# Windowed attention in a two-block transformer kernel: values held side by side in the array, results by features

**Profiler page.** The page is one execution under the profiler, slowest core; times in us unless marked ns, Lnnn a source line. Parts: engine busy times, 40 slices in busy tenths (PEclk is TensorE's granted clock), DMA queues, the critical chain, the costliest instruction groups (busy, mean ns, idle before and its releaser), DMA issues.

```text
span 1876.0 us, 24022 instructions
## 1 busy us (share of the span) xinstructions
PE 1836.3 (98%) x9314; PEld 1518.5 (81%) x9314; DVE 1059.8 (56%) x1875; ACT 811.8 (43%) x1598; POOL 227.8 (12%) x299
## 2 busy tenths in 40 slices
PE   7999999999999989999999999999999999999998
PEld 7778898888887878888888787777888988888887
DVE  5455543234436788897879945566545453333434
ACT  5255533232234565574645634444434442232333
POOL 0504000000000024133242330000110000000000
PEclk9999999999999999999999999999999999999999
DMA  7211333322332444444333452223344123222221
GB/s 237 79 57 35 105 124 110 92 90 90 102 98 76 144 122 138 120 132 139 121 123 125 134 204 90 89 95 130 113 146 158 57 74 118 90 90 90 90 90 67
DMA packets 128113, 205.65 MB, mean 110 GB/s; under 512 B 26352, under 2 KB 58288, under 8 KB 127360
## 3 DMA queue, kind: packets, MB, share of 16 engines
q1 hardware_dynamic: 118960, 167.09, 28.4%
q0 software_dynamic: 8464, 34.93, 5.2%
q10 hardware_dynamic: 576, 2.10, 0.3%
HBM read 191.37 MB, written 12.71 MB: 109 GB/s over the span
## 4 chain that ended last, share of the span: by engine, by line
PE 75%; DVE 15%; ACT 5%; issue 3%; POOL 1%; DMA 0%; DVEq 0%; ACTq 0%; POOLq 0%
PE m L1928 12%; PE m L1930 12%; PE m L1929 12%; PE m L1939 8%; PE m L1941 8%; PE m L1940 8%; PE s L2072 4%; DVE lo L1254 3%; PE s L2305 2%; DVE X L1608 2%; DVE X L1597 2%; PE m L2050 2%; PE m L2052 2%; PE m L2051 2%; ACT X L1121 1%
## 5 line engine op out<-in xcount | busy, mean ns | idle before, releaser
L1928 PE MATMUL m<-hH,hi 128*128 128x512 f32 (+1 forms) x1392 | 532.8, 383 | 5.8 <-DVE rl L1362 2.0
L1930 PE MATMUL m<-hH,lo 128*128 128x512 f32 (+1 forms) x1392 | 510.7, 367 | 0.0
L1929 PE MATMUL m<-hL,hi 128*128 128x512 f32 (+1 forms) x1392 | 510.0, 366 | 0.0
L1254 DVE TENSOR_TENSOR lo<-raw,hi 128x1024 fp32r<-128x1024 f32 x299 | 368.7, 1247 | 165.8 <-ACT hi L817 164.9
L817 ACT ACTIVATE hi<-raw 128x1024 fp32r<-128x1024 f32 x299 | 308.9, 1050 | 231.0 <-PE m L1941 127.1
L1928 PEld LDWEIGHTS m<-hH,hi 128*128 128x128 f32 x1392 | 264.4, 190 | 51.2 <-DVE rl L1362 4.5
L1930 PEld LDWEIGHTS m<-hH,lo 128*128 128x128 f32 x1392 | 264.0, 190 | 43.5
L1929 PEld LDWEIGHTS m<-hL,hi 128*128 128x128 f32 x1392 | 264.6, 190 | 40.0 <-issue 1.0
L1939 PE MATMUL m<-hi,hH 128*128 128x512 f32 (+1 forms) x320 | 134.2, 419 | 0.0
L1941 PE MATMUL m<-hi,hL 128*128 128x512 f32 (+1 forms) x320 | 122.7, 383 | 0.0
L1940 PE MATMUL m<-lo,hH 128*128 128x512 f32 (+1 forms) x320 | 122.2, 382 | 0.0
(11 more groups left out here) (311 smaller groups left out, 2870.5 us busy)
## 6 DMA issues: line engine op xcount, KB each, us to landing
raw<-in_w_in_dram SPq DMA_DIRECT2D x72, 512.0 KB, 3.7
raw<-in_w_down_dram SPq DMA_DIRECT2D x54, 512.0 KB, 3.7
hn<-scr_cs_dram POOLq DMA_DIRECT2D x32, 512.0 KB, 4.1
raw<-in_w_up_dram SPq DMA_DIRECT2D x32, 512.0 KB, 4.6
raw<-in_w_gate_dram SPq DMA_DIRECT2D x44, 256.0 KB, 2.9
raw<-in_w_up_dram SPq DMA_DIRECT2D x44, 256.0 KB, 3.1
raw<-in_w_in_dram SPq DMA_DIRECT2D x33, 256.0 KB, 3.0
raw<-in_w_out_dram SPq DMA_DIRECT2D x16, 512.0 KB, 3.7
```

The lines of the kernel that those rows point to most:

```text
L1254: e.tensor_tensor(d, r, h.bitcast(F32), ALU.subtract).then_inc(s_lo, 1)
L1928: e.matmul(bank, wh[:, kk, c], h[:, k, q], start=k == 0, stop=False)
L1929: e.matmul(bank, wh[:, kk, c], l[:, k, q], start=False, stop=False)
L1930: x = e.matmul(bank, wl[:, kk, c], h[:, k, q], start=False, stop=k == kt - 1)
```

**Starting point.**

- time, median of 3 runs: 1876.61 us (1876.45 to 1877.4)
- the profiled execution's own time: 1877.85 us
- its span: 1876.0 us
- TensorE matmuls busy: 1836.3 us, 98%
- VectorE busy: 1059.8 us, 56%
- ScalarE busy: 811.8 us, 43%
- granted TensorE clock, mean: 0.997 of full
- time of the second attention's values product: 1120.5 to 1320.1 us of the span

**Computes.**

```python
def windowed_gqa_sink(q, k, v, sink):
    ...
    s = jnp.einsum('bnqgrd,bnkgd->bngrqk', qb, kw).astype(jnp.float32) * (d ** -0.5) + bias[None]
    sink_f = sink.astype(jnp.float32).reshape(1, 1, kvh, r, 1, 1)
    m = jnp.maximum(jnp.max(s, axis=-1, keepdims=True), sink_f)
    p = jnp.exp(s - m)
    denom = jnp.sum(p, axis=-1, keepdims=True) + jnp.exp(sink_f - m)
    o = jnp.einsum('bngrqk,bnkgd->bnqgrd', (p / denom).astype(v.dtype), vw)
    return o.reshape(b, l, H * d)
...
    merged = (jax.nn.sigmoid(gate_a) * (attn @ w_attn_branch[i])
              + jax.nn.sigmoid(gate_b) * (ssd @ w_ssd_branch[i]))
```

**Patch.** The values product is swapped: the values of two heads are the weights, 64 columns each, in the left and the right half of the array, and the turned exponentials move, 128 columns. The result has the features of the two heads on partitions 0 to 63 and 64 to 127, with tokens along the free axis; four pairs share one bank. So the exponentials are divided by their sums before they are turned (two new multiplications on VectorE), the turns of ATT are gone, and each full bank goes straight to hH and hL (the first two through ATT, now SBUF storage for them alone, as hH is still in use). Turns and products move one slot later. The features are in another order, so `w_attn_branch_2` is loaded in matching rows, in two transfers of 64 partitions for each one before.

```diff
-A2_TURN = [s0("ga2") + s for s in (34, 50, 72, 93)]
-A2T_AT, A2S_AT = when(A2_TURN), when([s + 1 for s in A2_TURN])
+A2C_AT = when([A2_T[4 * i + 3] + 8 for i in range(2)])
+A2S_AT = when([s0("ga2") + 33 + i for i in range(2)] + [A2_T[4 * i + 3] + 8 for i in range(2, 8)])
...
+                    for x, h in enumerate(heads_of(2 * u)):
+                        src = A["w_attn_branch_2"][0][64 * h:64 * h + 128, c:c + 512].rearrange("(k p) n -> p k n", p=64)
+                        e.dma_start(r[64 * x:64 * x + 64, :, :], src).then_inc(s, 16)
...
@@ ScalarE @@
-                for q in A2S_AT.get(g, ()):
-                    for b in range(2):
-                        o.wait_ge(s_atr, 2 * q + b + 1)
-                        o.wait_ge(s_bank, BLK["ga3"].e0 + 4)
-                        dst = hH[:, 4 * b:4 * b + 4, 128 * q:128 * q + 128]
-                        e.activation(dst, side[b][:, :].rearrange("p (k t) -> p k t", k=4), ACT.Copy).then_inc(s_ahi2, 1)
+                for i in A2C_AT.get(g, ()):
+                    o.wait_ge(s_pv2, 4 * i + 4)
...
+                    e.activation(ATT[:, 4 * i:4 * i + 4, :], side[3][:, :].rearrange("p (k t) -> p k t", k=4), ACT.Copy).then_inc(s_a0, 1)
+                for i in A2S_AT.get(g, ()):
+                    q, k = i // 2, slice(4 * (i % 2), 4 * (i % 2) + 4)
+                    o.wait_ge(s_bank, BLK["ga3"].e0 + 4)
+                    if i < 2:
+                        o.wait_ge(s_a0, i + 1)
+                        src = ATT[:, k, :]
+                    else:
+                        o.wait_ge(s_pv2, 4 * i + 4)
+                        src = side[3][:, :].rearrange("p (k t) -> p k t", k=4)
+                    e.activation(hH[:, k, 128 * q:128 * q + 128], src, ACT.Copy).then_inc(s_ahi2, 1)
@@ VectorE @@
-                for p in A2_AT[3].get(g, ()):
+                for p in A2_AT[2].get(g, ()):
...
                     e.reciprocal(st(m + 4, 2), st(m + 4, 2)).then_inc(*o.own())
+                    o.settle()
+                    for x in range(2):
+                        s = SC[2 * (p % 2) + x][:, 0:128 * nk]
+                        e.tensor_scalar(s, s, st(m + 4 + x), None, ALU.mult).then_inc(s_nm2, 1)
+                for p in A2_AT[4].get(g, ()):
+                    f, lo_k, nk = attend2(p)
...
-                    d = r64(ATT[:, p // 8, :])[:, hA:hA + 5:4, :]
-                    e.tensor_tensor(d, r64(side[3][:, 0:128]), bc(st(m + 4, 2), 64), ALU.mult).then_inc(s_h2, 1)
@@ TensorE @@
-                for p in A2_AT[5].get(g, ()):
+                for p in A2_AT[6].get(g, ()):
...
-                    for x in range(2):
-                        kv = heads_of(f)[x] // 4
-                        o.wait_ge(s_cpa2 if x else s_cpd2, p + 1)
-                        for k in range(nk):
-                            y = e.matmul(side[3][:, 64 * x:64 * x + 64], PTB[2 * (p % 2) + x][:, 128 * k:128 * k + 128], V2[:, lo_k + k, 64 * kv:64 * kv + 64],
-                                         start=k == 0, stop=k == nk - 1)
+                    o.wait_ge(s_cpd2, p + 1)
+                    o.wait_ge(s_cpa2, p + 1)
+
+                    for k in range(nk):
+                        for x in range(2):
+                            kv = heads_of(f)[x] // 4
+                            y = e.matmul(side[3][64 * x:64 * x + 64, 128 * (f % 4):128 * (f % 4) + 128], V2[:, lo_k + k, 64 * kv:64 * kv + 64],
+                                         PTB[2 * (p % 2) + x][:, 128 * k:128 * k + 128], start=k == 0, stop=k == nk - 1)
                     y.then_inc(s_pv2, 1)
-                    read["side", 3] = (s_h2, p + 1)
-                for q in A2T_AT.get(g, ()):
-                    o.wait_ge(s_h2, 8 * q + 8)
-                    for b in range(2):
-                        claim("side", b)
-                        for k in range(4):
-                            c = 512 * b + 128 * k
-                            x = transpose(side[b][:, 128 * k:128 * k + 128], ATT[:, q, c:c + 128])
-                        x.then_inc(s_atr, 1)
-                        read["side", b] = (s_alo2, 2 * q + b + 1)
+                    if f % 4 == 3:
+                        i = p // 4
+                        read["side", 3] = (s_a0, i + 1) if i < 2 else (s_alo2, i + 1)
```

More of the change, by code:

```diff
@@ L388 @@
 GAIN_BEFORE, GAIN_LANDED = gains()
-PARTS = [1 if b.name == "bc0" and u == 0 else {"gu": 2, "bc": 2}.get(b.name[:2], 4 if b.name in ("ex0", "ex1") else 1) for b in BLOCKS for u in range(b.nu)]
+PARTS = [1 if b.name == "bc0" and u == 0 else {"gu": 2, "bc": 2, "wa": 2}.get(b.name[:2], 4 if b.name in ("ex0", "ex1") else 1) for b in BLOCKS for u in range(b.nu)]
 RAW_LANDED = [16 * sum(PARTS[j % NRAW:j + 1:NRAW]) for j in range(N_UNITS)]
@@ L490, in build @@
         s_xsv, s_xbk, s_q2, s_ga = sem("s_xsv"), sem("s_xbk"), sem("s_q2"), sem("s_ga")
-        s_sc2, s_mx2, s_ex2, s_tr2, s_cpd2, s_cpa2, s_pv2, s_h2 = (sem(f"s_{n}2") for n in ("sc", "mx", "ex", "tr", "cpd", "cpa", "pv", "hout"))
-        s_atr, s_ahi2, s_alo2 = sem("s_atr"), sem("s_ahi2"), sem("s_alo2")
+        s_sc2, s_mx2, s_ex2, s_tr2, s_cpd2, s_cpa2, s_pv2 = (sem(f"s_{n}2") for n in ("sc", "mx", "ex", "tr", "cpd", "cpa", "pv"))
+        s_nm2, s_a0, s_ahi2, s_alo2 = sem("s_nm2"), sem("s_a0"), sem("s_ahi2"), sem("s_alo2")
         s_mg, s_ghi, s_glo = sem("s_mg"), sem("s_ghi"), sem("s_glo")
@@ L583, in build @@
         SIGA, SIGB = XT, LOW
-        ATT = sb("ATT", [128, 4, D], c=P5)
+        ATT = sb("ATT", [128, 4, D], c=P5)[:, 0, :].rearrange("p (k t) -> p k t", k=8)
         SC = [sb(f"SC{i}", [128, 384], c=P5) for i in range(4)]
@@ L712, in load_unit @@
                     e.dma_start(r[:, :, :], rows(scr["ys"], u // 2, 0, 512)).then_inc(s, 16)
-                elif n[:2] in ("wa", "wu"):
+                elif n[:2] == "wa":
                     c = 512 * int(n[2])
-                    w = A["w_attn_branch_2" if n[1] == "a" else "w_out_2"][0]
-                    e.dma_start(r[:, :, :], rows(w, u, c, c + 512)).then_inc(s, 16)
+                    for x, h in enumerate(heads_of(2 * u)):
+                        src = A["w_attn_branch_2"][0][64 * h:64 * h + 128, c:c + 512].rearrange("(k p) n -> p k n", p=64)
+                        e.dma_start(r[64 * x:64 * x + 64, :, :], src).then_inc(s, 16)
+                elif n[:2] == "wu":
+                    c = 512 * int(n[2])
+                    e.dma_start(r[:, :, :], rows(A["w_out_2"][0], u, c, c + 512)).then_inc(s, 16)
                 elif n in ("xk", "xv"):
@@ L1137, in attention @@
             def attention(g):
-                for p in A2_AT[4].get(g, ()):
+                for p in A2_AT[5].get(g, ()):
                     f, lo_k, nk = attend2(p)
@@ L1152, in attention @@
                     e.activation(st(m + 6, 2), st(m + 6, 2), ACT.Exp).then_inc(s_ex2, 1)
-                for q in A2S_AT.get(g, ()):
-                    for b in range(2):
-                        o.wait_ge(s_atr, 2 * q + b + 1)
-                        o.wait_ge(s_bank, BLK["ga3"].e0 + 4)
-                        dst = hH[:, 4 * b:4 * b + 4, 128 * q:128 * q + 128]
-                        e.activation(dst, side[b][:, :].rearrange("p (k t) -> p k t", k=4), ACT.Copy).then_inc(s_ahi2, 1)
+                for i in A2C_AT.get(g, ()):
+                    o.wait_ge(s_pv2, 4 * i + 4)
+                    for f in range(2):
+                        o.wait_ge(s_os[f], 16 * 4)
+                    e.activation(ATT[:, 4 * i:4 * i + 4, :], side[3][:, :].rearrange("p (k t) -> p k t", k=4), ACT.Copy).then_inc(s_a0, 1)
[9 more added lines that the diff above has]
+                    e.activation(hH[:, k, 128 * q:128 * q + 128], src, ACT.Copy).then_inc(s_ahi2, 1)
                 for k in MH_AT.get(g, ()):
@@ L1656, in attention @@
                     e.tensor_scalar(st(m + 2, 2), st(m, 2), -1.0, None, ALU.mult).then_inc(s_mx2, 1)
[L1657 to L1665, removed]
-                    d = r64(ATT[:, p // 8, :])[:, hA:hA + 5:4, :]
-                    e.tensor_tensor(d, r64(side[3][:, 0:128]), bc(st(m + 4, 2), 64), ALU.mult).then_inc(s_h2, 1)
-                for q in A2S_AT.get(g, ()):
-                    for b in range(2):
-                        o.wait_ge(s_ahi2, 2 * q + b + 1)
-                        k, c = slice(4 * b, 4 * b + 4), slice(128 * q, 128 * q + 128)
-                        e.tensor_tensor(hL[:, k, c], side[b][:, :].rearrange("p (k t) -> p k t", k=4), hH[:, k, c].bitcast(F32), ALU.subtract).then_inc(s_alo2, 1)
+                for i in A2S_AT.get(g, ()):
+                    q, k = i // 2, slice(4 * (i % 2), 4 * (i % 2) + 4)
+                    o.wait_ge(s_ahi2, i + 1)
+                    src = ATT[:, k, :] if i < 2 else side[3][:, :].rearrange("p (k t) -> p k t", k=4)
+                    c = slice(128 * q, 128 * q + 128)
+                    e.tensor_tensor(hL[:, k, c], src, hH[:, k, c].bitcast(F32), ALU.subtract).then_inc(s_alo2, 1)
                 for k in MH_AT.get(g, ()):
@@ L2288, in attention @@
                 for x in range(2):
```

(27 more changed lines are left out.)

**Effect.** The kernel needs nearly the same time, 0.34% less.

The changed kernel takes 1870.54 us (median of 6 runs, 1868.63 to 1871.65), the one before 1876.58 us (6 runs, 1876.22 to 1877.51): a ratio of 0.9966, 95% interval 0.9955 to 0.9976, so 6 us faster. Its profiled execution has a span of 1868.5 us. Of the 7.5 us between the two spans 1.1 us lie ahead of the first scores of the attention (which start at 1107.94 us instead of 1109.03), where nothing was changed; the single spans of one kernel differ by that much. From the first scores to the last it went from 198.7 to 193.5 us, and after those by another 1.2 us.

What follows compares the result with a forecast made beforehand. TensorE, busy all 40 us from 1180 to 1220 us, was taken to set the pace. 1876.6 minus 4.3 (turns and scores' waits) minus 6 or 7 (values product) gave about 1865.5 us, range 1858 to 1872.

Steps and rivals of the forecast that it cites:

- column halves would do the same: Values product: column halves assumed to behave like the scores' row halves, 128 columns at 0.11 us a pair of passes.
- The turns of ATT: TensorE in the attention: removing 32 turns saves 3.2 us, and the scores' waits 1.1 us, together 4.3 us.
- all 1.1 us that the scores' weight loads stood idle: Scores waiting for the copies out of their banks: 1.1 us, counted fully as gain.
- The net gain of the product: Swapped values product: 0.08 us saved with two key blocks, 0.3 with three, over 16 pairs of each 6 us.
- entering and leaving: Change of the array's shape around each swapped values product: about 0.3 us added to its passes.
- the 1.24 of the forecast: Old values product with three key blocks: taken as about 1.24 us.
- VectorE has the room: VectorE: 64 added multiplications, some 25 us less the 9 us of L1667, fit in, as turns start one slot later.
- the extra groups of small matmuls: TensorE in the attention: additional groups of small matmuls cost under 1 us.
- The forecast's rival: Halves run one after the other and VectorE is late with its products: slower, about 1882 us; chance of slower 0.05.
- Its first part: Values product: halves run one after the other, changing shape at both ends each time, 0.3 us times 32, 10 us.
- the second part: VectorE late with its products in the attention; no separate size given.

**Why the prediction was right, and where it was off.**

**The direction and the time held.** The forecast was 1865.5 us with a range of 1858 to 1872, and faster with a chance of 0.86. Measured were 1870.54 us against 1876.58, 6.0 us less; the forecast gain was 11.

**Main cause: two column halves of TensorE work at the same time.** The values product of two heads took 1.26 us with three key blocks and 0.81 with two, and takes 0.81 and 0.59; over 16 pairs of each that is 10.7 us. With the same matmuls sent through one half, one after the other, it took 1.45 and 1.02 us, and the whole kernel 1885.78 us, against 1876.87 for the kernel before beside it. The forecast took this from the scores, whose two row halves it read as running side by side, and assumed that column halves would do the same. That step is shown right: in the middle of a product 8 passes are under way in 0.21 us, against 4 with one half. The Trainium skill, in "TensorEngine Tiling (Array Packing)", section Tiling Modes, says that different tiles can load weights and multiply in parallel; these counts agree.

**The turns of ATT.** The forecast was 4.3 us for 32 turns and the scores' waits behind them. With the turns alone left out of the kernel before, it took 1873.40 us against 1877.17: 3.8 us. Right but for the size of the waits. The forecast added all 1.1 us that the scores' weight loads stood idle. From the scores' start to the next matmul the one late group took 1.44 us where others like it took 0.85, so that only 0.6 us held TensorE up; with the 3.2 us of the turns that is 3.8.

**The net gain of the product.** The forecast was 6 to 7 us, with 0.3 us for entering and leaving. The time from the product's start to the next matmul fell by more, 10.7 us. Against that, from the start of the turns ahead of it to the product it is 0.42 us for three turns and 0.31 for two instead of 0.36 and 0.24 on average, 2.1 us together, and the first large matmul behind it holds the array for 0.34 us instead of 0.32, some 0.7 us. That leaves 7.9 us. Entering and leaving cost about 0.25 us a product instead of 0.3, and the old product with three key blocks took 1.26 us instead of the 1.24 of the forecast. Where no scores stood right ahead of the turns, the new change of shape ahead of the product shows as 0.09 us (0.31 instead of 0.22, and 0.42 instead of 0.33). The same page and section says that a change of mode drains TensorE; the time that each change costs here agrees.

**The step that failed: "VectorE has the room".** The 64 multiplications by the reciprocals of the sums are 0.38 us each (estimated 0.3 to 0.5), and from 1180 to 1220 us VectorE is busy for 28.15 of 40 us instead of 23.96; so on average there is room. The forecast put the delay that this work causes at nothing. But all of its work stands in one order, and one short piece of it, the copy that frees the single bank for the second head's turns, is one that TensorE waits for. The changed kernel lost 4.0 us there, the kernel before nothing. What stands ahead of the copy differs from place to place. With the multiplications left out, 2.3 us stayed; with the copy put ahead of them, 3.1 us. The two waits of 0.7 us right behind multiplications went in both; with the copy first, one of 0.8 us came at another pair. The longest, 1.2 us, comes from VectorE's own idle time of 1.99 us for ScalarE's hH, a piece of the split that this change put just behind the gate's projection and that stood behind two exponentials on ScalarE; one of 0.8 us has a weight split of 1.22 us ahead of the copy. These last two causes were read from the timeline; no run tested them.

**The sum.** 3.8 us for the turns and 7.9 for the product make 11.7; less 4.0 for the late copies is 7.7. The scores were followed by a large matmul 9 times before and are 17 times now, and the first large matmul behind them takes 0.34 us instead of 0.23, some 0.8 us for the eight more. Turns that stand right behind scores and ahead of a large matmul, 15 times instead of 8, take 0.06 us longer than others, another 0.4 us. That leaves 6.5; from the first scores to the end of the trace 6.4 us were gained, by the medians 6.0. The forecast had "under 1 us" for the extra groups of small matmuls and left it out of its sum; it was 1.2. So of the 11 us forecast, 4.0 went to the late copies and 1.2 to these groups.

**The way to the other side.** The forecast's rival was that the halves run one after the other and VectorE is late, at about 1882 us. Its first part, tried alone by sending both heads through one half, gave 1885.78 us. In the changed kernel that part didn't come true, and of the second part 4 us did.

**What to carry to other kernels.**

Where a product has only 64 output columns, make them the weights, and give two such products different halves of the array: TensorE ran them together, and the same matmuls in one half took 1.45 us instead of 0.81. Let their passes alternate: with one head's passes all issued ahead of the other's it took 1.07 us. Price a change of shape by the rows on both sides of it, not by the product alone. And when work is added to an engine off the critical path, look for the piece in its order that the critical engine waits for, and at what comes just ahead of it; the share of busy time doesn't show it.

**What the hardware showed that I had not expected.**

The halves overlap even when the passes aren't issued in turns. With all of one head's passes issued ahead of the other's, eight passes still took 0.59 us, as when they alternate, and twelve took 1.07 instead of 0.81. Within one half the passes start 0.109 us apart. Started strictly in the order of the program, the two heads would by an estimate have needed about 0.91 and 1.35 us: what they took in one half, 1.02 and 1.45, less one such distance. So passes of the second half began while the first still had passes to begin. The Trainium skill says in "TensorE: Matmul & The Clock Gate", Part 3, that matmuls start and end strictly in program order; for starts in different column halves this run doesn't agree, and the measurement decides.

Half as many weight columns give nothing by themselves when the moving side doubles: 128 columns of float32 moved through one half cost 0.109 us a pass, and 64 columns through the full array before cost 0.11 us too.
